# Conditioning panels by pairs, the first K jobs in two halves, K jobs ordered by chunk

### What is the reference?

```python
mod = silu(c) @ w_ada + b_ada                     # 1024 x 6144 weights, float32
sh1, sc1, ga1, sh2, sc2, ga2 = split(mod, 6)      # 1024 features each
h = rms_norm(x, g_mix) * (1.0 + sc1) + sh1
q_sb, k_sb, v_sb, q_g, k_g, v_g, r_g, a_low = split_columns(h @ w_in)
# then attention, gated linear attention, output projection, a squared-ReLU MLP, a final norm
```

### What was edited?

The panels of features 0 to 511 (first of sh1 and of sc1) are taken first, turned and used, then those of features 512 to 1023. Chunk 0 is modulated in two halves, and jobs 0 and 1 run their first four `k` between the pairs and the rest behind the second. The K jobs go chunk by chunk (K0 and K1 of chunk 0, then of chunk 1, then of chunk 2). The sums, norm and modulation of chunk 1 stand behind job 2 and those of chunk 2 behind job 3. `K1` is split ahead of the squares of chunks 1 and 2, whose `x` is loaded behind `K1`. The first four panels are loaded in two parts with a semaphore each.

```diff
+ADA_OF = [0, 2, 1, 3] + list(range(4, NADA))
+NTURN = NADA // 4 + 1
-JOBS = [(n_, "F", (m_, c_)) for n_, c_ in (("K0", 0), ("K0", 1), ("K0", 2), ("K1", 0), ("K1", 1), ("K1", 2)) for m_ in range(2)]
+JOBS = [(n_, "F", (m_, c_)) for c_ in range(3) for n_ in ("K0", "K1") for m_ in range(2)]
-SPLIT_AT = {2: "K1", 5: "QG", 9: "G", 15: "V0", ...
+SPLIT_AT = {5: "QG", 9: "G", 15: "V0", ...
     steps = [("squares", 0), ("sums", 0), ("norm", 0), ("split", "K0")]
-    for i in range(4):
-        steps.append(("ada", i))
-    steps.append(("ada_turn", 0))
-    steps += [("mul1", 0), ("modulate", 0), ("squares", 1), ("squares", 2)]
-    between = {0: [("sums", 1), ("sums", 2), ("norm", 1), ("norm", 2), ("modulate", 1)], 1: [("modulate", 2)], ...
+    steps += [("ada", 0), ("ada", 1), ("ada_turn", 0), ("mul1", 0), ("modulate", 0), ("half_job", 0), ("half_job", 1)]
+    steps += [("ada", 2), ("ada", 3), ("ada_turn", 1), ("mul1", 1), ("modulate", -1), ("split", "K1"), ("squares", 1), ("squares", 2)]
+    between = {2: [("sums", 1), ("norm", 1), ("modulate", 1)], 3: [("sums", 2), ("norm", 2), ("modulate", 2)], ...
...
                 if n[0] == "a":
-                    sp.dma_start(whole[s], ada_in[int(n[3:])].rearrange("p k c -> p (k c)")).then_inc(s_load[s], 16)
+                    i = int(n[3:])
+                    src, done = ada_in[ADA_OF[i]].rearrange("p k c -> p (k c)"), 0
+                    if i < 4:
+                        done = 2048
+                        sp.dma_start(whole[s][:, 0:done], src[:, 0:done]).then_inc(s_first[i], 16)
+                    sp.dma_start(whole[s][:, done:4096], src[:, done:4096]).then_inc(s_load[s], 16)
                     return
...
-                if n == "ada3":
+                if n == "K1":
                     load_x(1)
                     load_x(2)
...
-            def job(j):
+            def job(j, ks=range(KD)):
...
-                for k in range(KD):
+                for k in ks:
...
-                last.then_inc(s_job, 1)
+                if ks[-1] == KD - 1:
+                    last.then_inc(s_job, 1)
...
+                        if k == 4 and i < 4:
+                            pe.wait_ge(s_load[s], loads(f"ada{i}"))
...
+                elif step == "half_job":
+                    job(i, range(KD // 2))
                 elif step == "job":
-                    job(i)
+                    job(i, range(KD // 2, KD) if i < 2 else range(KD))
```

More of the change, by code:

```diff
@@ L165, in takes @@
     return sum(taken_by_act(k) == taken_by_act(i) for k in range(i + 1))
-SPLIT_AT = {2: "K1", 5: "QG", 9: "G", 15: "V0", 17: "RG0", 26: "Q0", 29: "V1", 37: "Q1", 39: "RG1"}
+SPLIT_AT = {5: "QG", 9: "G", 15: "V0", 17: "RG0", 26: "Q0", 29: "V1", 37: "Q1", 39: "RG1"}
 def early_script():
     steps = [("squares", 0), ("sums", 0), ("norm", 0), ("split", "K0")]
-    for i in range(4):
-        steps.append(("ada", i))
-    steps.append(("ada_turn", 0))
-    steps += [("mul1", 0), ("modulate", 0), ("squares", 1), ("squares", 2)]
-    between = {0: [("sums", 1), ("sums", 2), ("norm", 1), ("norm", 2), ("modulate", 1)], 1: [("modulate", 2)], 8: [("place_new", 0)], 12: [("constants", 0)]}
+    steps += [("ada", 0), ("ada", 1), ("ada_turn", 0), ("mul1", 0), ("modulate", 0), ("half_job", 0), ("half_job", 1)]
+    steps += [("ada", 2), ("ada", 3), ("ada_turn", 1), ("mul1", 1), ("modulate", -1), ("split", "K1"), ("squares", 1), ("squares", 2)]
+    between = {2: [("sums", 1), ("norm", 1), ("modulate", 1)], 3: [("sums", 2), ("norm", 2), ("modulate", 2)], 8: [("place_new", 0)], 12: [("constants", 0)]}
     gates = [("decay", i) for i in range(6)] + [("later", 0)] + [("suffix", i) for i in range(5)] + [("feat", i) for i in range(3)]
@@ L188, in early_script @@
         if j in (13, 25):
-            steps.append(("ada_turn", j // 12))
+            steps.append(("ada_turn", j // 12 + 1))
             if j == 25:
@@ L396, in build @@
     s_load = [sem(f"slot{i}_loaded") for i in range(NSLOT + 3)]
+    s_first = [sem(f"ada{i}_first_half_loaded") for i in range(4)]
     s_late = [sem(f"late_slot{i}_loaded") for i in range(NLATE)]
@@ L646, in _ @@
                     pool.wait_ge(s_x1, 4 * i + 4)
-                    pool.wait_ge(s_mul, 2)
+                    pool.wait_ge(s_mul, 3)
                     if i == 0:
@@ L666, in _ @@
                 elif step == "modulate":
+                    ks = range(1, KD, 2) if i > 0 else (1, 3) if i == 0 else (5, 7)
+                    i = max(i, 0)
                     cols = slice(i * CH, min((i + 1) * CH, TP))
-                    for k in range(1, KD, 2):
+                    for k in ks:
                         if i == 0:
@@ L859, in _ @@
                     s = SLOT[f"ada{i}"]
-                    pe.wait_ge(s_load[s], loads(f"ada{i}"))
-                    if i % 4 == 0:
-                        at_least(pe, s_rows, i // 4 - 1)
+                    if i < 4:
+                        pe.wait_ge(s_first[i], 16)
+                    else:
+                        pe.wait_ge(s_load[s], loads(f"ada{i}"))
+                    if i == 2 or i % 4 == 0:
+                        at_least(pe, s_rows, 1 if i == 2 else i // 4)
                     wk = whole[s].rearrange("p (k c) -> p k c", k=KD)
                     for k in range(KD):
+                        if k == 4 and i < 4:
+                            pe.wait_ge(s_load[s], loads(f"ada{i}"))
                         q = k % 4 * QUAD
-                        last = pe.matmul(bank[2 + i // 4 % 2][q:q + 8, :], cpad[:, k, i % 4, :], wk[:, k, :], start=(i % 4 == 0 and k < 4),
+                        last = pe.matmul(bank[2 + i // 4 % 2][q:q + 8, :], cpad[:, k, ADA_OF[i] % 4, :], wk[:, k, :], start=(i % 4 == 0 and k < 4),
                                          stop=(i % 4 == 3 and k >= 4), skip_group_check=True)
@@ L871, in _ @@
                     at_least(pe, s_mod, i)
-                    if i == 2:
+                    if i == 3:
                         pe.wait_ge(s_kgT, 1)
                     for m in range(4):
-                        last = pe.matmul(bank[4][:, 32 * i + 8 * m:32 * i + 8 * m + 8], rows[:, m * P:(m + 1) * P], gather, start=True, stop=True,
+                        at_ = 32 * max(i - 1, 0) + 8 * m
+                        last = pe.matmul(bank[4][:, at_:at_ + 8], rows[:, m * P:(m + 1) * P], gather, start=True, stop=True,
                                          skip_group_check=True)
                     last.then_inc(s_turn, 1)
+                elif step == "half_job":
+                    job(i, range(KD // 2))
                 elif step == "job":
-                    job(i)
+                    job(i, range(KD // 2, KD) if i < 2 else range(KD))
                 elif step == "alow":
@@ L885, in _ @@
                     pe.transpose(bank[7][0:RANK, 0:NEW], kgs[:, 256:GA_COLS], ident[0:NEW, 0:NEW]).then_inc(s_gp, 1)
-                    pe.wait_ge(s_mod, 2)
+                    pe.wait_ge(s_mod, 3)
                     for m in range(2):
@@ L935, in _ @@
                 elif step == "begin":
-                    pe.wait_ge(s_mod, NADA // 4)
+                    pe.wait_ge(s_mod, NTURN)
                 elif step == "score" and i % 2 == 0:
@@ L1046, in _ @@
                 elif step == "ada":
-                    if i % 4 == 3:
+                    if i % 4 == 3 or i == 1:
                         act.wait_ge(s_cond, i + 1)
-                        at_least(act, s_turn, i // 4)
+                        at_least(act, s_turn, 0 if i == 1 else i // 4 + 1)
                         act.copy(rows, bank[2 + i // 4 % 2]).then_inc(s_rows, 1)
                 elif step == "modulate":
+                    ks = range(KD) if i > 0 else range(4) if i == 0 else range(4, KD)
+                    if i < 1:
+                        act.wait_ge(s_mul, 1 - i)
+                        act.wait_ge(s_xn, 1)
+                        i = 0
                     n = CH if i < 2 else CH - NEW
-                    if i == 0:
-                        act.wait_ge(s_mul, 1)
-                        act.wait_ge(s_xn, 1)
                     if i == 2:
@@ L1124, in _ @@
                     act.wait_ge(s_gD, 8)
-                    act.wait_ge(s_turn, NADA // 4)
+                    act.wait_ge(s_turn, NTURN)
                     act.wait_ge(s_bias, 16)
@@ L1251, in _ @@
                     dve.wait_ge(s_vec, 32)
+                    g, parts = max(i - 1, 0), slice(i, 4, 2) if i < 2 else slice(0, 4)
                     for r in range(2):
-                        last = dve.tensor_tensor(modT[:, 16 * i:16 * i + 16, r].rearrange("p (s m) -> p s m", s=4),
-                                                 bank[4][:, 32 * i + r:32 * i + 32:2].rearrange("p (m s) -> p s m", m=4),
-                                                 vec[:, V_B + 16 * i:V_B + 16 * i + 16].rearrange("p (s m) -> p s m", s=4), ALU.add)
+                        last = dve.tensor_tensor(modT[:, 16 * g:16 * g + 16, r].rearrange("p (s m) -> p s m", s=4)[:, parts],
```

(15 more changed lines are left out.)

### What did one profiled run look like?

One profiled execution on the slowest core, in us unless ns is written; L12 is line 12 of the kernel. 1 busy time (PEld: TensorE's weight loads), 2 busy tenths in 40 slices (PEclk: granted clock), 3 DMA queues, 4 the chain that ended last, 5 costly groups with the idle time before them and its releaser, 6 DMA issues.

```text
span 497.7 us, 7993 instructions; the slowest of 8 cores (492.0 to 497.7 us)
## 1 busy us (share of the span) xinstructions
PE 444.9 (89%) x3447; PEld 390.6 (78%) x3447; DVE 158.2 (32%) x312; ACT 159.0 (32%) x309; POOL 96.7 (19%) x85
## 2 busy tenths in 40 slices
PE   0654989999999999999699989898999999999995
PEld 0202687888886889998688867776899999999995
DVE  1301784000001124283644756565323111100004
ACT  3202684221302561331646645467014100000002
POOL 3320236321330330160733150000010000000000
PEclk9865889999999999999899999997699999999999
DMA  7999704399954001203430072229999988870001
GB/s 201 343 338 307 265 1 168 109 319 352 308 190 157 13 1 70 99 1 96 167 122 2 14 211 115 86 102 313 334 318 365 308 280 277 294 267 1 1 1 45
DMA packets 15653, 86.64 MB, mean 174 GB/s; under 512 B 2153, under 2 KB 6650, under 8 KB 7938
## 3 DMA queue, kind: packets, MB, share of 16 engines
q1 hardware_dynamic: 13456, 81.73, 48.7%
q0 software_dynamic: 1280, 4.20, 2.7%
q10 hardware_dynamic: 882, 0.21, 0.2%
HBM read 84.75 MB, written 1.38 MB: 173 GB/s over the span
## 4 chain that ended last, share of the span: by engine, by line
PE 76%; DMA 9%; DVE 7%; ACT 6%; issue 2%; SPq 1%; DVEq 0%; ACTq 0%
PE psum L835 15%; PE psum L998 12%; PE psum L681 10%; PE psum L682 9%; PE psum L683 9%; DMA ada_whole_g<-ada 7%; PE psum L866 3%; PE psum L784 2%; PE psum L762 2%; PE psum L842 2%; PE psum L687 2%; DMA w_raw<-win 1%; PE psum L736 1%; ACT hT L1062 1%; DVE pa_sums L1226 1%
## 5 line engine op out<-in xcount | busy, mean ns | idle before, releaser
L681 PE MATMUL psum<-w_hi,hT 128*128 128x256 f32 (+1 forms) x320 | 94.9, 296 | 5.5 <-DVE rT L1306 4.6
L682 PE MATMUL psum<-w_lo,hT 128*128 128x256 f32 (+1 forms) x320 | 91.5, 286 | 0.0
L683 PE MATMUL psum<-w_hi,hT 128*128 128x256 f32 (+1 forms) x320 | 91.4, 286 | 0.0
L471 POOL TENSOR_TENSOR w_lo<-w_raw,w_hi 128x1024 fp32r<-128x1024 f32 (+1 forms) x24 | 59.3, 2490 | 143.1 <-ACT w_hi L1072 143.1
L681 PEld LDWEIGHTS psum<-w_hi,hT 128*128 128x128 f32 x320 | 61.5, 192 | 12.7 <-issue 5.8
L682 PEld LDWEIGHTS psum<-w_lo,hT 128*128 128x128 f32 x320 | 61.7, 193 | 0.1
L683 PEld LDWEIGHTS psum<-w_hi,hT 128*128 128x128 f32 x320 | 61.5, 192 | 0.0
L998 PE MATMUL psum<-hidden,w_late 128*128 128x136 f32 x512 | 59.5, 279 | 0.0
L998 PEld LDWEIGHTS psum<-hidden,w_late 128*128 128x128 f32 x512 | 59.4, 190 | 0.0
L835 PE MATMUL psum<-h2T,w_late 128*128 128x136 f32 x448 | 52.1, 279 | 0.0
L835 PEld LDWEIGHTS psum<-h2T,w_late 128*128 128x128 f32 x448 | 52.0, 190 | 0.0
(11 more groups left out here) (265 smaller groups left out, 666.9 us busy)
## 6 DMA issues: line engine op xcount, KB each, us to landing
w_late<-wup SPq DMA_DIRECT2D x16, 1024.0 KB, 12.6
w_late<-wdown SPq DMA_DIRECT2D x16, 1024.0 KB, 5.7
ada_whole_g<-ada SPq DMA_DIRECT2D x6, 2048.0 KB, 12.7
w_raw<-win SPq DMA_DIRECT2D x11, 1024.0 KB, 8.7
ada_whole_v<-ada SPq DMA_DIRECT2D x3, 2048.0 KB, 11.2
xT_raw<-xT SPq DMA_DIRECT2D x3, 1376.0 KB, 39.7
w_whole<-ada SPq DMA_DIRECT2D x2, 2048.0 KB, 22.3
w_late<-wout SPq DMA_DIRECT2D x4, 1024.0 KB, 8.1
```

Source lines behind the costliest of these rows:

```text
L471: eng.tensor_tensor(lo[s][:, c], raw[s][:, c], hi[s][:, c], ALU.subtract).then_inc(s_lo, 1)
L681: pe.matmul(out, w_hi, x_hi, start=(k == 0), stop=False)
L682: pe.matmul(out, w_hi, x_lo, start=False, stop=False)
L683: return pe.matmul(out, w_lo, x_hi, start=False, stop=last)
```

### How long did it take before?

| | before |
|---|---|
| time, median of 3 runs | 500.09 us (499.53 to 556.92) |
| the profiled execution | 499.39 us, span of its slowest core 497.7 us |
| TensorE busy | 444.9 us (89%) |
| VectorE / ScalarE / GpSimd busy | 158.2 / 159.0 / 96.7 us |
| HBM read | 84.75 MB, 173 GB/s over the span |
| chain that ended last, by engine | PE 76%, DMA 9%, DVE 7%, ACT 6% |

### What was expected?

The prediction took the VectorE chain to set the time through modulation 2, then TensorE as before. Modulation 2 ending later (+5.5), two fewer jobs (-7.6) and a cold start (+1.5) gave about -0.6 us: 499.3 us, range 495 to 503.5.

### Did it help?

Slower: a run takes 1.4% more time than it did.

The changed kernel takes 505.62 us (median of 4 runs, 504.86 to 506.99) where the kernel before takes 499.81 us in the same comparison: ratio 1.0139, 95% interval 1.0085 to 1.0193 (the ratio leaves out one execution of the kernel before that took 556.92 us). It is slower by 5.8 us, and above the range of the prediction.

What follows compares the result with a forecast made beforehand.

Steps and rivals of the forecast that it cites:

- +5.5 - 7.6 + 1.5 = -0.6 us: Whole forecast sum: modulation 2 ends 5.5 us later, two fewer jobs left save 7.6, a cold start costs about 1.5.
- The last conditioning panel's tail: Head of kernel: two-part load and half-job warm-up shorten the tail by about 3 us; chunk 0 modulated near 47 to 49.
- Chunk 2 was to land at 52.3 us: Loading K1 first lands chunk 2 near 52.3 instead of 49; squares take ScalarE to 54.8, VectorE to 56.8, then job 0 evacuated.
- TensorE was to idle from about 48 us until job 2: Before job 2: TensorE idle since about 48 us; job 2 starts cold at 57.3 and ends near 62.6.
- Modulation 1 was to start at 66.2 us: After job 2, chunk 1's sums and norm: modulation 1 starts 5.8 us late; modulation 2 ends at about 85, 5.5 later.
- Six jobs left instead of eight: Behind modulation 2: jobs 4 and 5 fit under it, so two fewer K jobs are left, saving 7.6 us.
- a cold start of 1.5: Before job 6: TensorE idles, so the job starts cold, costing about 1.5 us.
- TensorE was to be the bound as before: After the K jobs: TensorE bounds the rest as in the kernel before; no further term in the sum.
- the strongest way to slower: K0 holds slot 0 until job 9, delaying G some 12 us; if TensorE waits for G or next conditioning panel, 504 us.

### Why was the prediction wrong?

It forecast 499.3 us in a range of 495 to 503.5; the kernel took 505.62, and the kernel before 499.81.

**The main cause of the measured outcome** is a place in the script: the sums, norm and modulation of chunk 1 stand behind job 2, and job 2 waits for the bank of job 0, which VectorE evacuates only when it has added the squares of chunk 2, the last `x` to land. Modulation of chunk 1 therefore starts at 69.4 us in the mean of the cores instead of 59.9. With these three steps moved ahead of job 2, and nothing else, modulation 1 starts at 60.1 and the cores at full clock take 491.1 us, where the changed kernel takes 499.2 and the kernel before 494.7. **The second cause** is conditioning panel 7, which stands in the load queue behind G, whose slot K0 now holds up to job 9: with panel 7 loaded ahead of G, and nothing else, the wait for it is gone on every core, the time from the product of panel 6 to that of panel 8 falls from 25.2 to 22.3 us in the mean, from 28.0 where it was longest, and the cores at full clock take 495.2 us. With both moved they take 489.6. Either edit alone brings the kernel back to the one before or below it (with panel 7 moved alone 523.56 us beside 523.73 when measured together, with the three steps moved alone 520.05 beside 526.21), so the loss has two parts, and the first is called the main one because its removal gives more.

The forecast saw the first cause and made it too small, and left the second out of its sum. In the mean of the cores its balance of +5.5 - 7.6 + 1.5 = -0.6 us came out as +9.0 - 7.6 + 2.3 = +3.7 at the product of panel 6, and 3.0 more were lost on panel 7. Point by point:

- *The last conditioning panel's tail was to shrink by about 3 us, and chunk 0 to be modulated by 47 to 49 us.* It did not shrink. The last panel itself lands at 41.3 us in the mean instead of 40.4, the half jobs run, mostly at half clock, until 42.9 us on the profiled core, and both products follow in one go; chunk 0's second scale is ready at 48.7 us there (46.9 on the profiled core of the kernel before), and chunk 0 is modulated by 50.2 to 52.7 us. What the change does gain there is that only half of chunk 0 is left to modulate. With the old order of jobs put back, pairs and half jobs alone end modulation 2 at 76.1 us instead of 78.8.
- *Chunk 2 was to land at 52.3 us instead of 49, ScalarE to have squared it by 54.8, and job 0 to be evacuated from 56.8.* The mechanism was right and the size was off: VectorE's evacuation begins at 58.4 to 61.8 us, 59.9 in the mean. Two terms were too small. Chunk 2 lands at 50.7 us in the mean in the kernel before, not at 49, and at 52.5 to 57.6 (54.6) in the changed one, so that on five cores ScalarE waits for it until 54.1 to 57.6 us. And splitting K1, which the change puts ahead of the squares, stands nowhere in the sum, though it keeps ScalarE for 2.0 us. So ScalarE begins the squares at 50.4 to 52.9 us, and with 4.9 us for the two chunks it could not have ended before 55.3 to 57.8 on any core, whenever chunk 2 landed. The split on the slowest core:

```profile
51.05 1.98 ACT L1091 CAST w_hi<-w_raw 128x1024 fp32r<-128x1024 f32 x2
```

- *TensorE was to idle from about 48 us until job 2.* It ran the second halves of jobs 0 and 1 until 57.0 us on the profiled core and idled 5.3 us; the start of job 2, at 62.2 there, hangs on the bank alone.
- *Modulation 1 was to start at 66.2 us and modulation 2 to end at about 85.* They did so at 69.4 and 87.7 in the mean, 71.2 and 89.6 on the slowest core. From the evacuation to modulation 1 (9.4 us) and through modulation 2 (18.8 forecast, 18.4 on the slowest core) the steps took what was forecast; the whole error came in with the evacuation.
- *Six jobs left instead of eight, minus 7.6 us, and a cold start of 1.5.* The count was right: modulation 2 ends 9.0 us later but panel 6's product begins only 3.7 us later, so 5.3 came back. That is 7.6 less about 2.3 us for the cold start: VectorE waited 5.7 us for the next job on three cores and 6.9 on five, where it waited 4.1 before. (Three jobs take 11.6 us in the trace of the kernel before and not 11.4, which makes two of them 7.7.)
- *After that TensorE was to be the bound as before.* This is the step that failed outright. The load of G was seen to go out some 12 us late, and a wait for it or for the next conditioning panel was named only as the strongest way to slower, at 504 us; the sum had nothing for it. G went out 16.5 us late and itself delayed nothing; panel 7 behind it did. TensorE waited 2.7 to 3.5 us for it on four cores and then multiplied at a reduced clock (0.50 in the next 4 us on the slowest core), so that from panel 6's to panel 8's product took 26.7 to 28.0 us there, against 22.3 before. The time is that of the slowest core, and every one of the four slow spans (501.3 to 504.6 us) is a core that waited this way; the other four took 493.0 to 497.7.

Why four cores: take cores 0 and 1, 2 and 3, and so on as pairs, and count each core's time from its own first instruction. Then the two of a pair issue the load of panel 7 1.3 to 2.5 us apart, and in each pair the core that issues later waits longer from issue to landing (13.7 to 14.4 us) than the other (11.4 to 11.6). The Trainium skill, "HBM Reference", section "Specifications (TRN2)", says that the two cores of a pair share the bandwidth of one memory domain; the trace agrees with it, in that each pair has one slow and one faster landing. That sharing is the cause was not tried by an experiment, and how far the two cores of a pair started apart is not known here.

### What carries over to other kernels?

When work is reordered so that an operand lives longer, look at its slot: the load that waits for that slot stops everything behind it in the one queue, and the first to suffer may be a later load whose slot is free. Here K0's slot held back G, which lost nothing, and panel 7 behind it, which cost 3.0 us in the mean of the cores and up to 5.8 on one. Place the steps that feed the next stage (here sums and norm of a chunk) ahead of a job that has itself to wait for a bank, since TensorE takes its steps in the order of the script and passes that wait on to everything behind it; moving them by one job brought modulation 1 from 69.4 to 60.1 us. A saving of two jobs behind a wait (7.6 us) is worth nothing if the wait ends later by more (9.0 us). And when a change moves a step, such as the split of K1 here, give it a term in the sum of the engine that it is moved on.

### What did the runs show of the hardware that was not expected?

A wait of about 3 us on a load cost more than itself. On the slowest core, after some 3 us without a matmul, the granted clock was 0.50 in the next 4 us, panel 7's product took 3.60 us instead of 1.90 by the timeline, and the jobs behind it ran slow too; on the other three cores that waited so long, 2.8 to 3.5 us, the product took 2.65 to 3.60 us. On cores that waited 0.4 to 0.7 us it kept its 1.90 us. So a landing that took 2.0 to 2.7 us longer on one core of each pair became 4 to 5 us on the core that sets the time.

The same holds for a wait on a bank. Before the job behind modulation 2 TensorE was idle for 2.1 us or less in the kernel before, and no core ran that job slowly. It was idle for 4.3 us on all eight cores of the changed kernel, and VectorE then waited 5.7 us or more for the job on every one (granted clock 0.56 over 7 us on the slowest core). In the three executions with the sums of chunk 1 moved forward, alone or with panel 7, it was idle for 2.75 us on all 24 cores, and the job was slow on 7 of them and at full clock on 17. So the same gap can cost nothing on one core and 1.5 to 2.7 us on the next.
